# The first five weight pairs of layer 2, issued behind the last weight tile of layer 1's output projection instead of between its tiles

### Which function is being tuned?

```python
y = jnp.concatenate([y_a, y_b], axis=-1).astype(dtype)
return y @ wout                                  # layer 1: 2048 -> 1024
...
x = x + gate_x * y_x                             # gate_x is a slice of silu(c) @ ada_w[l] + ada_b[l]
...
p = h @ win                                      # layer 2: u and z, 4096 columns
y = _pool_mix(p[..., :D_INNER], pool_w, scale, rows) * jax.nn.silu(p[..., D_INNER:].astype(f32))
return y.astype(h.dtype) @ wout
```

### What was edited?

In the loop on SyncE, the first five pairs are no longer loaded one by one behind the tiles of steps 9 to 13. The line after the loop, which was there before and loaded what was left (pairs 5 to 8), now loads pairs 0 to 8.

```diff
                     sp.wait_ge(y_low, KB)
-                if b >= first + 5 and late < RING_LATE - RING:
-                    load_late(late)
-                    late += 1
             assert more == len(ada_later)
             for i in range(late, RING_LATE):
                 load_late(i)
```

### Where does the old version spend its time?

The page is one execution under the profiler, slowest core; times in us unless marked ns, Lnnn a source line. Parts: engine busy times, 40 slices in busy tenths (PEclk is TensorE's granted clock), DMA queues, the critical chain, the costliest instruction groups (busy, mean ns, idle before and its releaser), DMA issues.

```text
span 968.0 us, 13519 instructions; the slowest of 8 cores (958.1 to 968.0 us)
## 1 busy us (share of the span) xinstructions
PE 853.2 (88%) x4970; PEld 730.4 (75%) x4970; DVE 459.2 (47%) x550; ACT 325.1 (34%) x485; POOL 295.4 (31%) x181
## 2 busy tenths in 40 slices
PE   3572787779899999999999999999998997789996
PEld 2220666778799998989999688796785897769973
DVE  5431485673493605514124246567459345487102
ACT  7510433451312252322335527254275221220001
POOL 2400144241000316222164724826429332400000
PEclk9786669999989999999999999999999988989998
DMA  7442922323501313231635114235133449758850
GB/s 246 128 132 78 308 90 87 104 73 105 174 1 46 109 46 90 63 93 41 245 115 189 43 41 138 84 89 173 44 99 132 156 130 266 281 189 299 290 175 22
DMA packets 44681, 126.21 MB, mean 130 GB/s; under 512 B 11768, under 2 KB 15608, under 8 KB 44360
## 3 DMA queue, kind: packets, MB, share of 16 engines
q1 hardware_dynamic: 35720, 120.56, 38.6%
q10 hardware_dynamic: 8896, 4.78, 1.7%
HBM read 115.50 MB, written 9.83 MB: 129 GB/s over the span
## 4 chain that ended last, share of the span: by engine, by line
PE 63%; DMA 9%; DVE 7%; SPq 5%; POOL 4%; DVEq 3%; issue 3%; ACT 3%; POOLq 2%; ACTq 1%
PE ps L851 15%; PE ps L852 14%; PE ps L853 14%; PE ps L1232 6%; DMA ada<-in_ada_w 4%; PE ps L1141 3%; POOL w_lo L485 3%; PE ps L1262 3%; SPq L604 3%; DMA st_scratch<-st 2%; DMA w_raw<-in_tiles 2%; PE ps L1148 2%; SPq L612 2%; DVE acc L1681 2%; POOLq L839 2%
## 5 line engine op out<-in xcount | busy, mean ns | idle before, releaser
L485 POOL TENSOR_TENSOR w_lo<-w_raw,w_hi 128x1024 fp32r<-128x1024 f32 x70 | 180.6, 2583 | 299.2 <-ACT w_hi L1287 296.1
L1287 ACT ACTIVATE w_hi<-w_raw 128x1024 fp32r<-128x1024 f32 x70 | 72.9, 1053 | 64.7 <-DMA w_raw<-in_tiles 50.9
L851 PE MATMUL ps<-w_hi,h_hi 128*128 128x256 f32 x320 | 91.7, 286 | 0.0
L852 PE MATMUL ps<-w_lo,h_hi 128*128 128x256 f32 x320 | 91.3, 285 | 0.0
L853 PE MATMUL ps<-w_hi,h_lo 128*128 128x256 f32 x320 | 91.3, 285 | 0.0
L851 PE MATMUL ps<-hw,w_hi 128*128 128x368 f32 (+1 forms) x256 | 87.7, 343 | 1.4 <-POOL w_lo L485 1.4
L852 PE MATMUL ps<-hw,w_hi 128*128 128x368 f32 (+1 forms) x256 | 86.4, 337 | 0.0
L853 PE MATMUL ps<-hw,w_lo 128*128 128x368 f32 (+1 forms) x256 | 86.3, 337 | 0.0
L851 PE MATMUL ps<-h_hi,w_hi 128*128 128x512 f32 (+1 forms) x216 | 77.3, 358 | 2.7 <-DVE h_lo L1819 2.7
L1141 PE MATMUL ps<-p_buf,v_tok 128*128 128x368 f32 (+7 forms) x320 | 74.4, 377 | 5.9 <-DVEq L2109 5.6
L852 PE MATMUL ps<-h_lo,w_hi 128*128 128x512 f32 (+1 forms) x216 | 77.2, 357 | 0.0
(11 more groups left out here) (302 smaller groups left out, 1757.9 us busy)
## 6 DMA issues: line engine op xcount, KB each, us to landing
w_raw<-in_tiles SPq DMA_DIRECT2D x74, 512.0 KB, 3.7
w_two<-in_tiles SPq DMA_DIRECT2D x28, 1024.0 KB, 5.8
ada<-in_ada_w SPq DMA_DIRECT2D x32, 512.0 KB, 5.1
ada_buf<-in_ada_w SPq DMA_DIRECT2D x16, 512.0 KB, 16.7
x_raw<-in_x_tok SPq DMA_DIRECT2D x8, 512.0 KB, 12.3
hw<-hw_scratch SPq DMA_DIRECT2D x2, 1600.0 KB, 7.7
st_scratch<-st SPq DMA_DIRECT2D x16, 184.0 KB
v_raw<-st_scratch SPq DMA_DIRECT2D x5, 512.0 KB, 7.5
```

The costliest lines, as they stand in the source:

```text
L485: return eng.tensor_tensor(w_lo[s][:], w_raw[s][:], w_hi[s][:].bitcast(F32), ALU.subtract).then_inc(w_low, 1)
L851: pe.matmul(dst, ah, bh, start=start, stop=False)
L852: pe.matmul(dst, ah, bl, start=False, stop=False)
L1287: act.activation(dst[:], src[:], ACT.Copy).then_inc(w_high, 1)
```

### How long did it take before?

| | |
|---|---|
| median of three runs | 984.36 us (966.83, 984.36, 989.67) |
| the profiled execution, its time | 969.55 us |
| span of its slowest core (core 0) | 968.0 us |
| spans of the eight cores | 958.1 to 968.0 us |
| TensorE busy, share of the span | 853.2 us, 88% |
| VectorE / ScalarE / GpSimd busy | 459.2 / 325.1 / 295.4 us |
| moved by DMA | 126.21 MB, mean 130 GB/s |

### Did it help?

The edit saved 1.3% of the run time.

The changed kernel takes 954.64 us (median of four runs, 953.12 to 956.8), the kernel before, run beside it, 966.83 to 989.67. The ratio is 0.9869 with a 95% interval of 0.9835 to 0.9904: 12.7 us of the profiled 969.55. In some executions of any of these kernels, as in two of the four of the kernel before, the cores of one die or of both are granted a lower clock and the time is some per cent longer; the ratios leave these out, and where few others remain the interval is wide or missing. The forecast was 957.6 us, a ratio of 0.9877.

What follows compares the result with a forecast made beforehand. The prediction took TensorE's waits for weight tiles queued behind pairs in a full DMA line as the bound. Gains of 3.9 + 5.9 + 2.1 = 11.9 us took core 0 from 968.0 to 956.1; plus 1.55, 957.6 us, range 952 to 976.

Steps and rivals of the forecast that it cites:

- The bound: Projection, from step 8: TensorE waits for late weight tiles, 12.1 us on core 0, behind pairs in a full DMA queue.
- Step 10: Projection, core 0: without the pair ahead, its tile lands 3.9 us earlier; of 6.2 us idle, 2.3 us remain.
- if `inv` lands sooner: Sign in the changed kernel's profile that would show the prediction wrong: table `inv` landing earlier than before.
- Rival 1: Queue before step 10: the pair also slows `inv`, so no gap is left; 956.3 us, chance 0.13.
- Steps 11 to 14: Projection, core 0: the other four gaps, 5.9 us together, all go; bounds 3 to 5.9 us.
- The clock: Step 10, core 0: a 2.3 us gap brings no clock drop, saving 2.1 us; bounds 0 to 2.1.
- Rival 2: Step 10, core 0: the remaining gap still lowers the clock, 2.1 us more; 959.7 us, chance 0.20.
- the same drop: Projection, core 2: the clock loss assumed for core 0, 2.1 us, was also counted as gained there.
- Sum: Core 0's span: gains of 3.9, 5.9 and 2.1 make 11.9 us; core 0 still ends last, at 956.1.
- Rival 3: Steps 11 to 14: gaps only move, only step 10's 3.9 us are gained, clock drop stays; 965.6 us, chance 0.10.
- rival 4: Layer 2: TensorE starves, the last pair 41 us late; 998.7 us, chance 0.02.
- The cover in layer 2: Layer 2: pair 0 lands 19 us, pair 8 16 us before use; `g1_bc` up to 2 us late; cost 0.

Runs made afterwards that it cites:

- changed_third: The changed kernel run again with no edit, beside other kernels on one chip: ratio 0.9874 to the kernel before, profiled execution 951.45 us.
- behind_projection: Against the changed kernel, the five pairs wait for the end of the output projection: ratio 0.9934 to the kernel before, profiled execution 963.30 us.
- gate_load_first: Against behind_projection, `g1_bc` is issued ahead of all nine pairs instead of behind them: ratio 0.9866 to the kernel before, profiled execution 953.13 us.
- only_pair0: Against the changed kernel, one pair back between `inv` and step 10's tile: ratio 0.9894 to the kernel before, profiled execution 961.30 us.
- pairs_one_later: Against the kernel before, each of the five pairs one tile later, behind the tiles of steps 10 to 14: no ratio, profiled execution 966.40 us.

### Why was the prediction right, and where it missed?

*The bound.* The gaps before steps 10 to 14 were the cost of the pairs standing in the line. Shown: they go when the pairs go, 4 us of them come back with one pair, 8 with five pairs a tile later.

*Step 10, the term of 3.9 us with 2.3 us left over.* This step was sized for one condition and used for the time. The pair's place in the line is about 4 us: right, if a little large (before, the first pair landed 3.5 us behind `inv` in the mean of the eight cores, 2.9 to 4.8; the 3.9 is core 0's). The remainder was derived from a landing of `inv` of 10.4 us, which was core 0's in one execution; over eight cores it was 6.9 to 11.1 us. In the profiled run after, `inv` landed in 5.7 to 9.1 us, and no core kept the gap; step 10's tile took 6.5 us, not 10.6. By the prediction's own sign ("if `inv` lands sooner") this remainder missed. In the two later profiles `inv` took 7.9 and 8.0 us in the mean, and four cores of sixteen had a gap before step 10. Where `inv` did take 10.3 us (core 0 of changed_third) the gap was 2.13 us, beside the 2.3 forecast. Rival 1, that the pair also slows `inv`, is perhaps true in part: 1.3 us in the mean, with the doubts above.

*Steps 11 to 14, 5.9 us.* Gone, but for 1.3 us on core 3 and, in later runs, 0.3 to 1.2 us before single steps. The bound that a tile might be issued late behind a block's wait is what is left there, before step 14: on core 7 step 14's tile went out only behind the wait for the last block, at 812.79, and its step began with no slack.

*The clock, 2.1 us.* The size was right for core 0: its step 10 took 6.2 us, where a step at the full clock takes 4.2. But that a gap of 2.3 us brings no drop was read from a row that does not show it. On core 1 the step behind the gap of 2.92 us begins at full speed, and its fourth matmul is slow already (0.51 us, where 0.33 is full speed); the step took 5.83 us. On core 2, "the same drop" of 2.1 us was three slow steps, 4.7 us in all. Core 1 before:

```profile
819.78 0.51 PE L851 MATMUL ps<-y_hi,w_hi 128*128 128x368 f32 x1
```

And in the one place where the changed kernel kept a gap of the size forecast, the 2.13 us on core 0 of changed_third, the clock did fall: granted 0.57 from 802 to 806, slow from the third matmul on, and the step took 5.82 us. Rival 2 was right there, by 1.6 us.

```profile
802.62 0.51 PE L850 MATMUL ps<-y_hi,w_lo 128*128 128x368 f32 x1
```

```profile
802.00:806.00 4.00, 3.83 (x14) 3.86 (x15) 3.81 (x2) 2.12 (x2) 2.68 (x3) 0.57 0.59 186
```

In the profiled execution the term came out right because no such gap was left: luck for this step. There the granted clock is 1.00 in each stretch shown above, and on core 7 throughout from 784 to 840 us. What steps 9 to 15 took beyond 4.2 us each, in the mean over eight cores, was 3.2 us before and 0.1 after (0.1 and 0.3 in the two later profiles, 1.6 and 1.4 with one pair back, 2.1 with the pairs a tile later). With the gaps, 10.2 against 0.2, that makes 13.1 us for a mean core, beside the 12.7 of the ratio.

*Sum, and which core ends last.* The forecast was a sum for core 0. Core 0 gained 20.6 us between the two profiled executions, of which 14.2 at most can be this change: its step 10 tile was issued at 790.82 instead of 796.49, so 5.7 us lay ahead of the place that was changed, and differ from execution to execution. A forecast from one core of one execution is no better than that; the ratio of the runs, 12.7 us, is what the 11.9 us stand against. Its interval, 9.3 to 16.0 us, also holds rival 1 (13.3) and rival 2 (9.9), so the time chooses between none of the three, and only the traces do; rivals 3 (4.0) and 4 lie outside. In plain time 957.6 was 3.0 us above the median, and rival 1's 956.3 nearer.

*The cover in layer 2.* Forecast: pair 0 in 19 us ahead of its use, pair 8 16 us ahead. Measured on core 7: 838.58 - 823.9 = 14.7 us for pair 0. No wait for a pair; cost 0 as said. `g1_bc` was put up to 2 us late, and came just in time. This was the place where the change could have lost, and rival 4 named the wrong one of the two: not the pairs but what is queued behind them. With the pairs put off further, the small load came late in behind_projection and cost 6.3 us; the first pair came late in gate_load_first and cost nothing.

*The rate of the line.* A pair at its new place took 3.2 us, not 3.9; with nothing but tiles, pairs and the last block in the queue the core moved 330 to 360 GB/s (rows below). By this the estimate of 2.9 us a pair from the Trainium skill's HBM Reference (Specifications) is the nearer one at the new place, and 3.9 us at the old.

```profile
816.00:820.00 4.00, 4.00 (x26) 4.00 (x25) 0.72 (x1) 1.10 (x2) 0.00 (x0) 1.00 1.00 360
...
824.00:828.00 4.00, 4.00 (x26) 4.00 (x25) 2.80 (x2) 0.39 (x1) 1.17 (x1) 1.00 1.03 330
```

*Rival 3.* Not seen: in the changed kernel's three profiles no core has over 1.4 us of gaps before steps 11 to 14.

### What carries over to other kernels?

When TensorE waits for a transfer of a usual size that takes three times its usual time, list what stands ahead of it in the same queue, and price each by the distance between landings. Put the loads that nobody needs soon behind those that are needed next, and then look at the small loads behind them: here one of these was the first to be late. And take the condition of such a sum (here one table's landing) from all cores, not from the one that ended last.

### What did the runs show of the hardware?

*A gap's length alone does not say whether the clock drops.* The first matmul behind a gap of 2.50 us ran slow (0.65 us) on core 2 of only_pair0; behind one of 3.17 us it ran fast (0.40) on core 3 of pairs_one_later. The whole step took 5.80 us on the one and 4.29 on the other. The profiles of this study have 146 gaps before steps 9 to 15. A slow step (5.6 to 7.0 us, where the others took 4.2 to 4.3) followed none of the 69 gaps under 1.89 us, 36 of the 64 between 1.89 and 3.28, and all 13 of 3.76 or more. Nor does the first matmul tell: 29 of those 36 slow steps began with one at full speed. TensorE's timelines of those two cores:

```profile
803.33 0.65 PE L851 MATMUL ps<-y_hi,w_hi 128*128 128x368 f32 x1 [2.50 <-POOL w_lo L485]
```

```profile
817.25 0.40 PE L851 MATMUL ps<-y_hi,w_hi 128*128 128x368 f32 x1 [3.17 <-POOL w_lo L485]
```

*A later start can be free.* In gate_load_first layer 2 began later behind the projection's end than in the changed kernel, by 2.8 to 3.1 us on cores 0, 3, 5 and 7 and by 0.5 to 0.9 on the others. It lost nothing: from the projection's end to the end of the span the changed kernel takes 120.4 us and gate_load_first 120.5, in the mean over eight cores. On core 3 its first 128 matmul records took 16.22 us, where core 7 of the changed kernel needed 858.39 - 838.58 = 19.8 for the same (gate_load_first, core 3, then the changed kernel, core 7):

```profile
841.59 16.22 PE L1229 MATMUL ps<-own,w_two 128*128 128x128 f32 x128 [5.49 <-ACT own L1647]
```

```profile
840.02 0.46 PE L1229 MATMUL ps<-own,w_two 128*128 128x128 f32 x2 [0.26 <-ACT own L1647]
840.74 17.65 PE L1229 MATMUL ps<-own,w_two 128*128 128x128 f32 x122 [0.26 <-ACT own L1647]
```

The difference of 3.6 us has two parts. The early starter gets its input in pieces: its first six records wait for ScalarE's `own` before every second one and take 840.74 - 838.58 = 2.2 us, while at the full clock 128 take 14.29, so six take 0.7: 1.5 us. The late starter finds all pieces there. The other part is the clock. It fell in both kernels, in gate_load_first on core 3 before layer 2 began at 841.59, in the changed kernel on core 7 only after it had begun at 838.58. By an estimate from the rows below, core 7 ran 6.9 us of layer 2 at the lower level and core 3 3.5 us, which costs half of that, 3.4 and 1.8 us, so 1.6 us of difference. (Core 3, then core 7.)

```profile
836.00:840.00 4.00, 0.10 (x1) 0.00 (x0) 3.48 (x6) 1.21 (x3) 0.00 (x0) 0.79 0.85 273
840.00:844.00 4.00, 2.41 (x11) 2.44 (x12) 3.40 (x6) 2.02 (x6) 0.00 (x0) 0.50 1.01 351
844.00:848.00 4.00, 4.00 (x33) 4.00 (x32) 3.92 (x2) 0.00 (x0) 0.00 (x0) 0.86 1.00 297
```

```profile
836.00:840.00 4.00, 0.92 (x4) 0.60 (x5) 3.48 (x6) 1.21 (x3) 0.00 (x0) 1.00 1.01 335
840.00:844.00 4.00, 3.72 (x12) 2.69 (x13) 3.41 (x6) 2.02 (x5) 0.00 (x0) 0.57 1.03 300
844.00:848.00 4.00, 4.00 (x23) 4.00 (x23) 3.92 (x2) 0.00 (x0) 0.00 (x0) 0.57 0.92 328
```
